# Local attention with values and turned maps as high and low parts side by side, and an uneven dealing of gate products in the first attention stage

## The chip, the cores and the metric

One Trainium2 chip, all 8 cores, each with its own tokens. Cores 0 to 5 hold the 2048 tokens of the sample in six overlapping runs of 384 tokens, cores 6 and 7 the 512 tokens of the prompt. The cores don't talk to each other. The metric is the device time of the slowest core in microseconds.

## What is computed

One mixer layer over a normalised input, cut to what matters here:

```
h = rms_norm(x); qa, ka, va, za, qb, kb, vb, zb, qc, kc, vc, zc, ga, gb, gc = split(h @ w_in)
A: 4 heads, differential attention over all keys:  a = p0 - lam * p1;  o = a @ v
B: 8 heads, 2-D neighbourhood attention with a learned bias:  p = softmax(q k^T * scale + bias);  o = p @ v
C: 8 query heads on 2 key heads, window of 128, a sink per head:
   p = softmax([q k^T * scale - slope * dist, sink])[:-1];  o = p @ v
m = sigmoid(ga) * proj_a(oa * silu(za)) + sigmoid(gb) * proj_b(ob * silu(zb)) + sigmoid(gc) * proj_c(oc * silu(zc))
y = x + m @ w_out
```

## The kernel before

Each core runs five stages in order, with a barrier of all engines between them: values (`stage_values`), queries and keys (`stage_queries_keys`), attention A over all 16 key tiles (`stage_attend_a`, tiles named aa), the grid attention B (`stage_attend_grid`, gw), the sliding window C (`stage_attend_slide`, sw) and the merge (`stage_merge`, mrg). B and C share `stage_attend_window`.

Exactness comes from splitting. A float32 operand X is held as a high part, X rounded to the type fp32r, in which TensorE makes one pass, and a low part, X minus the high part, also fp32r. ScalarE makes high parts by a copy, GpSimd or VectorE low parts by a subtraction. A product is then high by high, high by low and low by high. Operands kept as plain float32 are multiplied in two recorded passes each: so the maps are turned (a product with the identity) and applied to the values in all three attention stages.

A unit is one head and one tile of 128 of the core's own queries: 12 in A, 24 each in B and C. In B and C a unit does this (line numbers of the profile):

- TensorE: scores of 640 (B, in two banks of 320) or 384 (C) keys, two products each (L1218, L1219).
- VectorE: one instruction adds bias or distance and takes the maximum (L1136), the maximum is negated (L1141), the sum inverted (L1149, in C after adding the sink, L1147).
- ScalarE: the exponent with its sum (L1173), in C the sink's exponent (L1176).
- TensorE turns the map tile by tile into PSUM (L1230), B in groups of 3 and 2 tiles, C in one of 3. ScalarE copies it to SBUF (L1184).
- TensorE applies it: five (B) or three (C) products with the turned map as stationary operand and 64 columns of values as moving operand (L1242). VectorE scales the result by the inverted sum into rows (L1155). After the last unit the rows are turned back (L1264) and copied (L1202).

The order is written by hand, one loop per engine, and each engine's queue is in order. TensorE's step u is: pieces of the gate products, turn of unit u-2, scores of u, apply of u-3. ScalarE's: a gate that ended, exponent of u-1, copy of the turned map u-2. VectorE's: output of u-4, scores of u, inverted sum of u-1. GpSimd makes low parts of weights alone.

The products of the input with the gates' weights fill TensorE's gaps: `JOBS` lists them, 24 products of 384 columns per job (`PRODUCTS`), 0.5 MB of weights each, in a ring of three (`job_helpers`: load, high part L1005, low part L1012, products L1023). `share_out` deals the products of a stage's jobs over its steps by weights: A has 7 jobs, 3 products in each of four pieces per step and none in the last step; the grid has 4 jobs, 72 products in the step ahead of the first scores and then about 0.9 per step; the slide stage has 11 jobs, about 9.4 per step. When a job ends ScalarE copies its gate (`take_gate`, L881 in A, L1188 in B and C), makes the high part of the weights three jobs on and loads those five on.

In A, GpSimd also scales the first map (L803) and VectorE combines the two maps (L836, L839); `begun` says ahead of which unit GpSimd makes which job's low weights. SP issues the loads: in A the tables of distances, the weights 1 to 3, key maps and values; in B the bias of each unit in a ring of five (three of them loaded during A), values in four parts, and each head's keys and queries.

The slide stage loads its first head, its distances and its values itself when it begins.

Of the kernel before, what the change touches and what calls it, by code (L numbers as in the profile page):

```python
# [52 lines left out]
BIAS_AHEAD = 3  # L53
# [15 lines left out]
def bias_tiles(near):  # L69
    w = SEE_B * P  # L70
    return [near[:, n * w:(n + 1) * w] for n in range(BIAS_AHEAD)]

# [32 lines left out]

def token_cols(h, slot):

    own, n = SLOT_AT[slot]
    cols = slice(n * P, (n + 1) * P)
    return (h["q_hi"], h["q_lo"], cols) if own else (h["kv_hi"], h["kv_lo"], cols)  # L110


def stage_values(nc, t, const, h, scratch, ahead):
# [21 lines left out]
    with ExitStack() as ctx:  # L135
        pool = Pool(nc, ctx, "val", const["sems"])
# [38 lines left out]
        acc_ready, copied, stored = pool.sem("acc_ready"), pool.sem("copied"), pool.sems("stored", n_out)  # L175
        block = ctx.enter_context(nc.Block(no_gpsimd_drain=True))
# [330 lines left out]
def stage_queries_keys(nc, t, const, h, scratch, z, z_late, fetch_ahead, ahead):  # L507
# [18 lines left out]
    with ExitStack() as ctx:  # L526
        pool = Pool(nc, ctx, "qk", const["sems"])
# [15 lines left out]
        z_ready = pool.sem("z_ready")  # L543
        block = ctx.enter_context(nc.Block(no_gpsimd_drain=True))
# [179 lines left out]
def stage_attend_a(nc, t, const, h, ring, gates, jobs, near, near_in, maps, ahead, o):  # L724
# [16 lines left out]
    assert len(jobs) * PRODUCTS % (4 * (steps - 1)) == 0 and (steps - 1) % len(jobs) == 0  # L741
    pieces = share_out(jobs, [1] * 4 * (steps - 1) + [0] * 4)
    ending = [ending_jobs(pieces[4 * n:4 * n + 4]) for n in range(steps)]

    begun = [[], [1], [2]] + [[j + 3 for j in ending[n]] for n in range(2, steps)]
    begun[2] += [j + 3 for n in range(2) for j in ending[n]]
    with ExitStack() as ctx:
# [17 lines left out]
        applied, o_done, taken = pool.sem("applied"), pool.sem("o_done"), pool.sem("taken")  # L765
        block = ctx.enter_context(nc.Block(no_gpsimd_drain=True))

        @block.sync
        def _(sp):
            for a in range(H_A):  # L770
                s = a % 2
                for c in range(2):
# [14 lines left out]
                if a == 0:  # L787
                    load_w(sp, 3)
# [71 lines left out]
        def _(act):  # L860
# [23 lines left out]
            for step in range(steps + 1):  # L884
# [10 lines left out]
                if step < 2:  # L895
                    high_w(act, step + 1)
# [154 lines left out]
def stage_attend_window(nc, t, const, tag, h, ring, gates, jobs, o, n_kv, k_name, q_tile, v_name, see, keys, table, sink, first_weight,  # L1051
                        space, ahead=None):
# [10 lines left out]
    n_v = max(n_kv // 2, 1)  # L1063
    n_bank = 2 if w > 512 else 1
# [3 lines left out]
    n_group, n_acc, n_o = len(groups), (1 if w > 512 else 2), (1 if w > 512 else 2)  # L1068
    steps = units + 4
    load_w, high_w, low_w, multiply = job_helpers(t, h, ring)  # L1070
    pieces = share_out(jobs, [first_weight] + [1] * (steps - 1))
    ending = [ending_jobs([piece]) for piece in pieces]
    with ExitStack() as ctx:
        pool = Pool(nc, ctx, tag, const["sems"])

        (k, q_hi, q_lo), n_room = window_operands(space, n_kv, wide)
        k += [pool.sb(f"k{s}", [P, wide], F32R)[:] for s in range(n_room, n_kv)]
        v = pool.sb("v", [P, keys, n_kv * HD])
        prob = [pool.sb(f"prob{s}", [P, w]) for s in range(4)]
        turned = [pool.sb(f"turned{s}", [P, w]) for s in range(2)]  # L1080
        stat = [pool.sb(f"stat{s}", [P, 6]) for s in range(8)]
        tick = pool.sb("tick", [P, 1])
        o_rows = pool.sb("o_rows", [P, OWN, H_B * HD])
        score = [pool.ps(f"score{s}", [P, bank_w]) for s in range(2)]
        turn = [pool.ps(f"turn{s}", [P, 512]) for s in range(2)]
        o_ps = [pool.ps(f"o_ps{s}", [P, 512]) for s in range(n_o)]
        acc = [pool.ps(f"acc{s}", [P, TQ]) for s in range(n_acc)]

        head_in, v_in = ([ahead] if ahead else [pool.sem("head_in")]) + pool.sems("head_in", H_B - 1), pool.sems("v_in", n_v)
        scored, masked, max_ready = pool.sem("scored"), pool.sem("masked"), pool.sem("max_ready")  # L1090
        exp_done, sum_done, inv = pool.sem("exp_done"), pool.sem("sum_done"), pool.sem("inv")
        turn_done, turn_read = pool.sem("turn_done"), pool.sem("turn_read")
        applied, o_done, taken = pool.sem("applied"), pool.sem("o_done"), pool.sem("taken")
        back_done, back_read = pool.sem("back_done"), pool.sem("back_read")
# [4 lines left out]
        def _(sp):  # L1099
            def load_v(part):  # L1100
                cols = slice(part * n_kv * HD // n_v, (part + 1) * n_kv * HD // n_v)
                sp.dma_start(v[:, :, cols], t[v_name][:, :, cols].rearrange("n p c -> p n c")).then_inc(v_in[part], 16)
# [6 lines left out]
            if not ahead:  # L1109
                load_one(0)  # L1110
            table["load"](sp, 0, masked)
            table["load"](sp, 1, masked)
            load_v(0)
            for u in range(2, units):
                if 0 < u // OWN < n_v and u % OWN == 0:
                    load_v(u // OWN)
                if u % OWN == 2 and u // OWN + 1 < H_B:
                    load_one(u // OWN + 1)
                table["load"](sp, u, masked)

        @block.gpsimd
        def _(pool_e):
            for j in range(jobs[0] + 3, jobs[-1] + 4):
                low_w(pool_e, j)

        @block.vector
        def _(dve):
            def scores_of(u):
                a, st = u // OWN, stat[u % 8]
                dve.wait_ge(scored, u + 1)  # L1130
                if u >= 4:
                    dve.wait_ge(turn_done, n_group * (u - 3))
# [3 lines left out]
                dve.tensor_tensor_reduce(out=halves(prob[u % 4][:]), in0=halves(score[u % 2][:])[:, :, 0:part_w],  # L1136
# [14 lines left out]
            def take_output(u):  # L1151
                a, i = u // OWN, u % OWN
                dve.wait_ge(applied, u + 1)
                dve.wait_ge(inv, u + 1)
                dve.tensor_scalar(o_rows[:, i, a * HD:(a + 1) * HD], o_ps[u % n_o][:, 0:HD], stat[u % 8][:, 4:5], None,  # L1155
# [608 lines left out]
```

## Time and profile before

| | us |
|---|---|
| median of three runs | 895.54 (893.51 to 937.75) |
| the profiled execution, its own time | 898.33 |
| its span, core 4 (slowest) | 896.6 |
| spans of the other cores | 864.9 to 889.3 |
| TensorE busy on core 4 | 839.3 (94%) |
| VectorE, ScalarE, GpSimd busy | 485.0, 414.3, 304.4 |

The profile is of one execution on all cores; a view is of core 4 unless it says otherwise. PE is TensorE's products, PEld its weight loads, DVE VectorE, ACT ScalarE, POOL GpSimd, SP the queue that issues most transfers. Times are from the start of the core's span. Matmuls are pipelined, so the time from the start of one to the start of the next, and not the duration, says what one costs in a stream. PEclk is the granted share of TensorE's full clock of 2.4 GHz.

### The profile page before, as it was taken

The numbers are of one execution on the slowest core, as the hardware profiler recorded it, in microseconds if no ns is written. First come the engines' busy times: TensorE is split into PE (matmuls) and PEld (weight loads), VectorE is DVE, ScalarE is ACT, GpSimd is POOL, SyncE is SP. The second block draws the span as 40 slices with busy tenths as digits, with TensorE's granted clock in tenths as the row PEclk, the third lists the DMA queues.
The fourth block names the chain that finished last, engine by engine and source line by source line (L and its number), as shares of the span: only waits on it lengthen the run. The fifth ranks groups of instructions, "written<-read, shape, count | busy, mean of one in ns | idle before, by whom it ended". The sixth has DMA issues, their size and how long they took to land. (4 is left out here: it accounts for less than half of the span.)

```text
span 896.6 us, 13169 instructions; the slowest of 8 cores (864.9 to 896.6 us)
## 1 busy us (share of the span) xinstructions
PE 839.3 (94%) x4906; PEld 793.0 (88%) x4906; DVE 485.0 (54%) x896; ACT 414.3 (46%) x794; POOL 304.4 (34%) x170
## 2 busy tenths in 40 slices
PE   5999999899999999987999999889998999999996
PEld 3788789899999999986899898889988998899986
DVE  3655422147888888947755655105434564846721
ACT  4443320035444555534555555335554666773420
POOL 4100040215335354644434333130012233447761
PEclk8999999899999999997788888799999999999998
DMA  6444243115355364499917250179918222234543
GB/s 190 136 142 139 91 121 118 68 67 128 110 161 140 105 189 159 125 265 301 242 44 181 62 161 24 48 200 276 238 55 240 78 71 92 72 93 123 150 154 115
DMA packets 64945, 122.72 MB, mean 137 GB/s; under 512 B 7281, under 2 KB 40305, under 8 KB 63474
## 3 DMA queue, kind: packets, MB, share of 16 engines
q1 hardware_dynamic: 61570, 109.82, 43.3%
q10 hardware_dynamic: 3312, 12.06, 4.5%
q8 instruction: 40, 0.66, 0.3%
q14 instruction: 23, 0.19, 0.1%
HBM read 96.49 MB, written 25.36 MB: 136 GB/s over the span
## 5 line engine op out<-in xcount | busy, mean ns | idle before, releaser
L1012 POOL TENSOR_TENSOR keep_turns<-keep_x,keep_turns 128x1024 fp32r<-128x1024 f32 (+1 forms) x43 | 89.5, 2083 | 168.8 <-ACT keep_turns L1005 168.7
L664 DVE RECIPROCAL qk_qk<-qk_qk 128x384 f32<-128x384 f32 (+3 forms) x47 | 113.4, 2413 | 21.6 <-ACT qk_qk L621 21.6
L502 POOL TENSOR_TENSOR early_lo<-keep_x,early_hi 128x1024 fp32r<-128x1024 f32 x25 | 60.0, 2399 | 79.2 <-ACT early_hi L498 79.2
L803 POOL TENSOR_TENSOR aa_prob<-aa_prob,aa_stat 128x2048 f32<-128x2048 f32 x12 | 43.2, 3601 | 87.9 <-DVE aa_stat L854 87.9
L587 POOL TENSOR_TENSOR qk_qk_lo<-qk_qk,qk_qk_hi 128x384 fp32r<-128x384 f32 (+3 forms) x47 | 46.1, 981 | 78.7 <-ACT qk_qk_hi L629 78.7
L692 PE MATMUL qk_acc<-keep_turns,early_hi 128*128 128x416 f32 (+2 forms) x208 | 68.6, 330 | 3.6 <-PEq L135 3.6
L693 PE MATMUL qk_acc<-early_kv_lo,early_hi 128*128 128x416 f32 (+2 forms) x208 | 68.6, 330 | 0.0
L694 PE MATMUL qk_acc<-keep_turns,early_lo 128*128 128x416 f32 (+2 forms) x208 | 68.5, 329 | 0.0
L692 PE MATMUL qk_acc<-keep_q_hi,early_hi 128*128 128x384 f32 x200 | 67.1, 336 | 0.8 <-DVE qk_qk L666 0.6
L693 PE MATMUL qk_acc<-keep_q_lo,early_hi 128*128 128x384 f32 x200 | 66.9, 334 | 0.0
L694 PE MATMUL qk_acc<-keep_q_hi,early_lo 128*128 128x384 f32 x200 | 66.9, 334 | 0.0
L945 PE MATMUL aa_o_ps<-aa_turned,aa_v 128*128 128x128 f32 x384 | 61.6, 316 | 4.2 <-ACT keep_o_a L877 4.2
L945 PEld LDWEIGHTS aa_o_ps<-aa_turned,aa_v 128*128 128x128 f32 x384 | 59.6, 229 | 6.3 <-issue 5.7
L422 PE MATMUL val_pair<-early_hi,keep_turns 128*128 128x512 f32 (+1 forms) x152 | 59.3, 390 | 3.0 <-POOL early_lo L308 1.5
L611 ACT ACTIVATE keep_z_early<-qk_acc 128x384 f32<-128x384 f32 (+3 forms) x47 | 22.2, 473 | 85.4 <-PE qk_acc L694 78.9
L872 ACT ACTIVATE aa_turned<-aa_turn 128x512 f32<-128x512 f32 x48 | 28.5, 597 | 70.6 <-PE aa_turn L934 70.2
L1012 POOL TENSOR_TENSOR keep_turns<-keep_w_raw,keep_turns 128x1024 fp32r<-128x1024 f32 (+1 forms) x21 | 42.0, 1999 | 48.0 <-ACT keep_turns L1005 48.0
L423 PE MATMUL val_pair<-early_lo,keep_turns 128*128 128x512 f32 (+1 forms) x152 | 57.7, 380 | 0.0
L424 PE MATMUL val_pair<-early_hi,early_kv_lo 128*128 128x512 f32 (+1 forms) x152 | 57.6, 379 | 0.0
L821 DVE CUSTOM_DVE_ANT_0 aa_prob<-aa_score,aa_dist 128x1024 f32<-128x1024 f32 x32 | 39.1, 1221 | 32.9 <-issue 32.8
L922 PE MATMUL aa_score<-keep_turns 128*128 128x512 f32 x96 | 46.8, 488 | 10.1 <-DVE aa_stat L821 5.6
L1005 ACT ACTIVATE keep_turns<-keep_x 128x1024 fp32r<-128x1024 f32 (+1 forms) x43 | 38.6, 897 | 38.1 <-PE mrg_acc L1023 28.5
(195 smaller groups left out, 2250.6 us busy)
## 6 DMA issues: line engine op xcount, KB each, us to landing
keep_x<-in_w_qk SPq DMA_DIRECT2D x25, 512.0 KB, 5.1
keep_turns<-q SPq DMA_DIRECT2D x96, 96.0 KB, 6.1
keep_turns<-k_a SPq DMA_DIRECT2D x16, 512.0 KB, 7.5
keep_x<-in_w_mrg ACTq DMA_DIRECT2D x15, 512.0 KB, 3.9
keep_x<-in_x SPq DMA_DIRECT2D x12, 512.0 KB, 3.7
keep_x<-in_w_mrg SPq DMA_DIRECT2D x12, 512.0 KB, 4.5
keep_near<-in_bias_b SPq DMA_DIRECT2D x15, 320.0 KB, 8.2
v_a<-val_v_out SPq DMA_DIRECT2D x16, 256.0 KB, 2.7
```

The source lines that it names most:

```text
L422: pe.matmul(out, hi[:, k, cols], w_hi[:, k, w], start=(k == 0), stop=False)
L423: pe.matmul(out, hi[:, k, cols], w_lo[:, k, w], start=False, stop=False)
L424: last = pe.matmul(out, lo[:, k, cols], w_hi[:, k, w], start=False, stop=(k == KD - 1))
L502: pool_e.tensor_tensor(w_lo[n % n_w], w_raw[n % 2], w_hi[n % n_w].bitcast(F32), ALU.subtract).then_inc(w_low, 1)
L587: pool_e.tensor_tensor(qk_lo[m % 2][:, 0:w], qk[m % 2][:, 0:w], qk_hi[m % 2][:, 0:w].bitcast(F32), ALU.subtract).then_inc(lo_ready, 1)
L664: dve.reciprocal(r[:, 0:w], r[:, 0:w]).then_inc(inv_ready, 1)
L692: pe.matmul(out, w_hi[s][:, k, :], hi[:, k, cols], start=(k == 0), stop=False)
L693: pe.matmul(out, w_hi[s][:, k, :], lo[:, k, cols], start=False, stop=False)
L694: last = pe.matmul(out, w_lo[s][:, k, :], hi[:, k, cols], start=False, stop=(k == KD - 1))
L922: pe.matmul(score[n % 2][:, b:b + 512], q_hi[s][:, rows], k[s][:, cols], start=True, stop=False)
L945: last = pe.matmul(o_ps[:], v[u // OWN % 2][:, m, :], turned[u % 2][:, m, :], start=(m == 0), stop=(m == KEYS_A - 1))
L1012: pool_e.tensor_tensor(w_lo[j % n][:, 0:ks, :], raw[j % n][:, 0:ks, :], w_hi[j % n][:, 0:ks, :].bitcast(F32), ALU.subtract).then_inc(w_low, 1)
```

## The change

It rewrites the body of `stage_attend_window`, moves some loads, and deals the gate products anew.

- The turned map is kept as high and low part side by side (256 columns per key tile): ScalarE makes the high part from PSUM, VectorE the low part. The values are kept as high and low part side by side as well, 128 stationary columns; ScalarE and GpSimd make them, in four parts (B) or one (C). Applying is one product of 256 moving columns per key tile, with the values as stationary operand. The result holds four blocks, of which three are added up: ScalarE copies all from PSUM, VectorE adds two blocks, GpSimd adds the third into `o`. No turning back is left.
- The map is normalised by GpSimd before it is turned, with the inverted sum.
- The turn of a unit moves from step u+2 to u+3, apply from u+3 to u+4; five map buffers instead of four.
- Products are dealt by lists: the grid 2, 22, 24, 24 and then 1 per step; the slide stage 3, 15, 15, 15, 12, then 8 per step, and 10, 10, 12, 12 at the end; A 6 per piece in the first three steps and 2 per piece after.
- Six biases are held and all loaded during A; the slide stage's first head and distances are loaded at the end of the grid's list of loads.
- Semaphores of the first two stages are cleared at the start of the second and third stage.

The core of the diff:

```diff
@@ stage_attend_a
-    pieces = share_out(jobs, [1] * 4 * (steps - 1) + [0] * 4)
+    shares = [6] * 12 + [2] * (4 * steps - 12)
+    pieces = share_out(jobs, shares)
     ending = [ending_jobs(pieces[4 * n:4 * n + 4]) for n in range(steps)]
-    begun = [[], [1], [2]] + [[j + 3 for j in ending[n]] for n in range(2, steps)]
-    begun[2] += [j + 3 for n in range(2) for j in ending[n]]
+    begun = [[1], [2]] + [[] for n in range(steps - 1)]
+    for n in range(steps):
+        begun[n + 1] += [j + 3 for j in ending[n]]
...
-                        load_w(sp, c + 1)
+                        load_w(sp, 2 * c + 1)
+                        if c == 0:
+                            load_w(sp, 2)
                         sp.dma_start(dist[c + 1], t["dist_a"][:, c + 1, :]).then_inc(dist_in[c + 1], 16)
...
-                if a == 0:
-                    load_w(sp, 3)
...
-                if step < 2:
-                    high_w(act, step + 1)
+                if step == 0:
+                    high_w(act, 1)
+                    high_w(act, 2)
@@ stage_attend_window, GpSimd
-            for j in range(jobs[0] + 3, jobs[-1] + 4):
-                low_w(pool_e, j)
+            for step in range(steps + 1):
+                if 0 < step < steps:
+                    for j in ending[step - 1]:
+                        low_w(pool_e, j + 3)
+                        pool_e.wait_ge(ring["w_low"], j + 4)
+                if 2 <= step < units + 2:
+                    normalise(step - 2)
+                for part in range(n_v):
+                    if step == 3 + part * per_v:
+                        low_values(part)
+                        pool_e.wait_ge(v_low, len(low_at) * (part + 1))
+                if step >= 6:
+                    pool_e.wait_ge(scaled, min(step - 1, units))
+                    add_output(step - 6)
+                    pool_e.wait_ge(o_done, step - 5)
@@ VectorE
+            def low_turned(u):
+                for n, tiles in enumerate(groups):
+                    g, at = n_group * u + n, slice(tiles[0], tiles[-1] + 1)
+                    dve.wait_ge(turn_high, g + 1)
+                    dve.tensor_tensor(turned[u % 2][:, at, 1, :], turn[g % 2][:, 0:len(tiles), :],
+                                      turned[u % 2][:, at, 0, :].bitcast(F32), ALU.subtract).then_inc(turn_low, 1)
...
-                if step >= 4:
-                    take_output(step - 4)
+                if step >= 5:
+                    sum_output(step - 5)
+                if 3 <= step < units + 3:
+                    low_turned(step - 3)
                 if step < units:
                     scores_of(step)
                 if 1 <= step <= units:
                     invert_sum(step - 1)
@@ ScalarE
+                if u >= 5:
+                    copy_output(u - 5)
                 if 1 <= u <= units:
                     exponent(u - 1)
-                if 2 <= u < units + 2:
-                    take_turned(u - 2)
+                for part in range(n_v):
+                    if step == 3 + part * per_v:
+                        high_values(part)
+                if 3 <= u < units + 3:
+                    high_turned(u - 3)
@@ TensorE
             def turn_map(u):
-                pe.wait_ge(exp_done, per_exp * (u + 1))
+                pe.wait_ge(scaled, u + 1)
...
             def apply(u):
...
+                pe.wait_ge(turn_low, n_group * (u + 1))
                 if u >= n_o:
-                    pe.wait_ge(o_done, u - n_o + 1)
+                    pe.wait_ge(out_added, u - n_o + 1)
                 for n in range(see):
-                    last = pe.matmul(o_ps[u % n_o][:, 0:HD], turned[u % 2][:, n * P:(n + 1) * P], v[:, i + n, cols],
+                    last = pe.matmul(o_ps[u % n_o][:], v[part % n_ring][:, i + n, side, places, :].rearrange("p a c -> p (a c)"),
+                                     turned[u % 2][:, n, :, :].rearrange("p a c -> p (a c)"),
                                      start=(n == 0), stop=(n == see - 1))
...
-                if 2 <= u < units + 2:
-                    turn_map(u - 2)
+                if 3 <= u < units + 3:
+                    turn_map(u - 3)
                 if 0 <= u < units:
                     scores(u)
-                if u >= 3:
-                    apply(u - 3)
+                if u >= 4:
+                    apply(u - 4)
@@ the stages' calls
-        stage_attend_window(nc, t, const, "gw", h, ring, gates, jobs, o, H_B, "k_b", 4, "v_b", SEE_B, KEYS_B, table, False, 81, space_r, first_in)
+        stage_attend_window(nc, t, const, "gw", h, ring, gates, jobs, o, H_B, "k_b", 4, "v_b", SEE_B, KEYS_B, table, False,
+                            [2, 22, 24, 24] + [1] * 23 + [0, 1], space_r, first_in,
+                            None, after)
...
+        stage_attend_window(nc, t, const, "sw", h, ring, gates, jobs, o, KV_C, "k_c", 8, "v_c", SEE_C, KEYS_C, table, True,
+                            [3, 15, 15, 15, 12] + [8] * 20 + [10, 10, 12, 12], space_r,
+                            first_in, first)
```

## Rows read from the trace of the kernel before

**Rows 1.** Spans and mean granted clock of the cores.

```profile
core 0: 867.3 us, clock 0.984
...
core 4: 896.6 us, clock 0.941
```

**Rows 2.** Core 4 by stage (A, grid, slide, merge): length, busy time of each engine, PEclk, DMA.

```profile
404.50:586.40 181.90, 170.31 (x936) 155.85 (x936) 98.70 (x216) 91.00 (x125) 64.45 (x21) 0.79 0.50 130
586.40:669.30 82.90, 77.55 (x565) 74.50 (x565) 32.14 (x144) 45.50 (x107) 9.53 (x4) 0.96 0.78 204
669.30:756.30 87.00, 81.49 (x541) 79.92 (x541) 43.31 (x168) 47.79 (x122) 26.33 (x12) 0.98 0.43 122
756.30:896.60 140.30, 128.41 (x728) 126.07 (x728) 71.02 (x88) 63.58 (x112) 72.08 (x40) 0.98 0.41 117
```

**Rows 3.** TensorE's waits, start of A: total us, times, longest.

```profile
PE aa_score L922 <- DVE aa_stat L821: 5.6, 2, 3.5
```

**Rows 4.** Timeline of grid units: start, duration, engine, line, operation.

```profile
647.85 0.06 DVE L1134 MEMSET gw_tick<- 128x1 f32 x1
...
648.88 0.83 ACT L1173 ACTIVATE gw_prob<-gw_prob,gw_stat 128x640 f32<-128x640 f32 x1 [0.69 <-DVE gw_stat L1141]
...
649.71 0.74 ACT L1184 ACTIVATE gw_turned<-gw_turn 128x384 f32<-128x384 f32 x2
...
655.12 0.06 DVE L1134 MEMSET gw_tick<- 128x1 f32 x1
```

**Rows 5.** TensorE's streams: products (chain), 256 columns, turns, score, passes of apply (timeline).

```profile
769.03 76.98 PE mrg_acc L1023 x444
...
333.64 0.28 PE L692 MATMUL qk_acc<-keep_turns,early_hi 128*128 128x256 f32 x1
333.76 0.28 PE L693 MATMUL qk_acc<-early_kv_lo,early_hi 128*128 128x256 f32 x1
...
651.18 0.62 PEld L1230 LDWEIGHTS gw_turn<-keep_ident,gw_prob 128*128 128x128 f32 x5
...
652.33 0.30 PE L1219 MATMUL gw_score<-gw_k,keep_turns 128*128 128x320 f32 x1
...
652.47 1.00 PE L1242 MATMUL gw_o_ps<-gw_v,gw_turned 128*128 128x64 f32 x8
```

**Rows 6.** Timeline of TensorE, first scores of the slide stage.

```profile
676.22 0.69 PE L1218 MATMUL sw_score<-keep_turns 128*128 128x384 f32 x1 [3.60 <-DMA keep_turns<-q]
```

**Rows 7.** Single lines: count, duration in ns (least, median, most), first and last start.

```profile
L1184 ACT ACTIVATE gw_turned<-gw_turn x48: 370/423/491, 604.6 to 663.8; 128x384 f32<-128x384 f32 x24, 128x256 f32<-128x256 f32 x24
...
L1452 DVE TENSOR_TENSOR keep_near<-mrg_acc,keep_g x24: 556/558/558, 804.4 to 852.3; 128x384 f32<-128x384 f32 x24
...
L803 POOL TENSOR_TENSOR aa_prob<-aa_prob,aa_stat x12: 3600/3602/3603, 413.1 to 554.0; 128x2048 f32<-128x2048 f32 x12
...
L1441 DVE TENSOR_TENSOR mrg_m_lo<-keep_near,mrg_m_hi x8: 544/1524/2364, 816.1 to 857.4; 128x384 fp32r<-128x384 f32 x8
```

**Rows 8.** Timeline of slide units, VectorE and ScalarE.

```profile
711.81 0.28 DVE L1155 TENSOR_SCALAR sw_o_rows<-sw_o_ps,sw_stat 128x64 f32<-128x64 f32 x1
712.02 0.61 DVE L1136 CUSTOM_DVE_ANT_0 sw_prob<-sw_score,slide_dist,keep_sink 128x384 f32<-128x384 f32 x1
...
712.86 0.62 ACT L1173 ACTIVATE sw_prob<-sw_prob,sw_stat 128x384 f32<-128x384 f32 x1 [0.78 <-DVE sw_stat L1141]
...
717.91 0.28 ACT L1176 ACTIVATE sw_stat<-keep_sink,sw_stat 128x1 f32<-128x1 f32 x1
718.09 0.48 ACT L1184 ACTIVATE sw_turned<-sw_turn 128x384 f32<-128x384 f32 x1
```

**Rows 9.** Timeline of ScalarE in A: high weights 3.

```profile
425.94 1.06 ACT L1005 ACTIVATE keep_turns<-keep_x 128x1024 fp32r<-128x1024 f32 x1 [5.43 <-DMA keep_x<-in_w_mrg]
```

**Rows 10.** Core 4, two stretches, columns as in rows 2.

```profile
415.00:425.00 10.00, 6.53 (x26) 5.42 (x25) 9.06 (x19) 4.92 (x6) 6.03 (x3) 0.76 1.00 305
623.00:632.00 9.00, 9.00 (x50) 8.91 (x50) 3.20 (x16) 3.87 (x9) 0.00 (x0) 0.62 1.06 253
```

More of the change, by code:

```diff
@@ L1048, in window_operands, with stage_attend_window @@
     return (k, q[0:2 * H_B:2], q[1:2 * H_B:2]), len(k)
-def stage_attend_window(nc, t, const, tag, h, ring, gates, jobs, o, n_kv, k_name, q_tile, v_name, see, keys, table, sink, first_weight,
-                        space, ahead=None):
+def stage_attend_window(nc, t, const, tag, h, ring, gates, jobs, o, n_kv, k_name, q_tile, v_name, see, keys, table, sink, shares,
+                        space, ahead, first=None, after=None):
     units = H_B * OWN
@@ L1063, in stage_attend_window @@
     n_v = max(n_kv // 2, 1)
+    per_v = units // n_v
+    n_ring = min(n_v, 2)
+    n_place = 2 if per_kv == 1 else 3
+    if per_kv == 1:
+        high_at = [(slice(side, side + 1), side) for side in range(2)]
+        low_at = [(slice(side, side + 1), 1 - side) for side in range(2)]
+    else:
+        high_at, low_at = [(slice(0, 2), 0), (slice(0, 2), 2)], [(slice(0, 2), 1)]
     n_bank = 2 if w > 512 else 1
@@ L1067, in stage_attend_window @@
     groups = [range(0, 3), range(3, see)] if w > 512 else [range(see)]
[L1068 to L1069 removed]
+    n_group, n_acc, n_o, n_prob = len(groups), (1 if w > 512 else 2), (1 if w > 512 else 2), 5
+    steps = units + 5
     load_w, high_w, low_w, multiply = job_helpers(t, h, ring)
[L1071 removed]
+    assert len(shares) == steps and sum(shares) == PRODUCTS * len(jobs)
+    pieces = share_out(jobs, shares)
     ending = [ending_jobs([piece]) for piece in pieces]
+    assert ending[-1] == [jobs[-1]]
     with ExitStack() as ctx:
@@ L1107, in load_one @@
                           own_keys, head_in[a])
-            if not ahead:
-                load_one(0)
             table["load"](sp, 0, masked)
             table["load"](sp, 1, masked)
-            load_v(0)
+            for part in range(n_ring):
+                load_v(part)
             for u in range(2, units):
-                if 0 < u // OWN < n_v and u % OWN == 0:
-                    load_v(u // OWN)
+                if u % per_v == OWN + 2 and u // per_v + n_ring < n_v:
+                    load_v(u // per_v + n_ring)
                 if u % OWN == 2 and u // OWN + 1 < H_B:
@@ L1271, in load_bias, with stage_attend_grid @@
     sp.dma_start(bias[slot], t["bias_b"][u]).then_inc(bias_in[slot], 16)
-def stage_attend_grid(nc, t, const, h, ring, gates, jobs, near, bias_in, space_r, first_in, o):
-    w, slots = SEE_B * P, len(bias_in)
+def stage_attend_grid(nc, t, const, h, ring, gates, jobs, bias, bias_in, space_r, first_in, after, o):
+    slots = len(bias_in)
     with ExitStack() as ctx:
-        pool = Pool(nc, ctx, "grid", const["sems"])
-        bias = bias_tiles(near) + [pool.sb(f"bias{s}", [P, w])[:] for s in range(BIAS_AHEAD, slots)]
         def load(sp, u, masked):
```

180 lines of the change are left out of this document (110 added, 70 removed).

## The prediction

> **What bounds the kernel now.** I read the spans of the cores first, then the stages of the slowest core, then single units of each stage. Core 4 ends last, 29.3 us after core 0 [rows 1]. On core 4 the stages A, grid, slide and merge take 181.9, 82.9, 87.0 and 140.3 us, with TensorE busy 91 to 94% of each and VectorE only 39% of the grid and 50% of the slide stage [rows 2]. So TensorE paces all four. In stage A core 4 was granted 0.79 of the clock; in the others 0.96 to 0.98.
>
> Three stretches matter. At the start of A TensorE twice waits for VectorE, 5.6 us together [rows 3]. In the grid, units follow each other in (655.12 - 647.85) / 3 = 2.42 us [rows 4], which is TensorE's own work: 0.9 product at 76.98 / 444 = 0.173, five turns in 0.62, four scores of 320 columns at 0.14 from start to start (0.56), and ten 64-column passes at 1.00 / 8 = 0.125 (1.25), together 2.6 by these pitches [rows 5], so nothing else sets the pace. The slide stage has 9.4 products per step, 1.63 us, three turns 0.37, two scores 0.35, six passes 0.75: 3.1 us. It opens with 3.60 us of waiting for head 0's queries [rows 6].
>
> **Applying the maps: removed.** The new product has 256 moving columns in the rounded type: 0.12 from start to start (333.64, 333.76, [rows 5]), five of them 0.60 instead of 1.25 per grid unit, three 0.36 instead of 0.75 per slide unit. TensorE's unit becomes 0.17 + 0.62 + 0.56 + 0.60 = 1.95 us in the grid, and 8 products, 1.38 + 0.37 + 0.35 + 0.36 = 2.46 us in the slide stage. The turns back at each stage's end go too (under 2 us a stage).
>
> **Applying the maps: added.** Per unit VectorE gets the low parts of the turned map (two in the grid) and the sum of the output; ScalarE the copy of 256 output columns; GpSimd the normalisation and the last addition. High parts stand where the plain copy stood. VectorE's own work in the grid is then 1.03 to the maximum, 0.15, 0.49 + 0.35 for the low parts and some 0.25 for the sum: 2.3 to 2.6 us. That alone would leave the pace of before. But the written order ties two engines into a ring. In its step VectorE does low_turned(u-2) ahead of scores_of(u+1); ScalarE does exponent(u) ahead of high_turned(u-2). So every unit runs
>
> max(u) -> exp(u) -> high(u-2) -> low(u-2) -> max(u+1),
>
> and nothing in it overlaps. Its price from starts: from the memset to the exponent 648.88 - 647.85 = 1.03; from the exponent to the next activation 649.71 - 648.88 = 0.83 [rows 4]; high part of 384 columns 0.49 [rows 7]; hand-over 0.03 to 0.1; low part of 384 columns 0.558 by the nearest row (L1452, also PSUM with SBUF), of 256 columns 0.12 less by ScalarE's step from 491 to 370 ns, so 0.43 [rows 7]; each less 0.07, since a short VectorE instruction lets the next start 0.07 ahead of its end (711.81 + 0.28 against 712.02, [rows 8]): 0.49 + 0.36. Sum 3.2 us per grid unit, where 2.42 stood. TensorE, 1.95, is under it and so is covered; the copy and the sum (0.37, 0.25) lie in the waits of the ring, and GpSimd's normalisation of 640 columns has a step to spare: 3.60 us for 2048 columns [rows 7] bounds it at 1.13 from below, and I take 1.1 to 1.6.
>
> In the slide stage the ring is (712.86 - 712.02) 0.84 + exponent 0.62 + sink (718.09 - 717.91) 0.18 [rows 8] + 0.49 + 0.03 + 0.49 = 2.65 us. At each job's end ScalarE has a gate (384 columns like the high part, 0.49), and high weights (1.06, [rows 9]), ahead of the copy (0.37) and the exponent: 1.9 us where 0.03 + 0.49 + 0.84 = 1.34 are free, 0.6 late; in the steady part a job ends every third step, so 2.83 us per unit against 3.1.
>
> **Values.** High parts of the grid's values, two activations of 448 columns, 1.0 us together, stand between the exponent and high_turned: three of the four parts lie on the ring, +3.0. The first part and the slide's lie in the fill.
>
> **Grid, sum.** Before, 72 products (12.5 us) stood ahead of the first score, with VectorE idle. Now they stand between the first three: 12.5 + 3 x 0.6 = 14.2 to unit 2; 21 rings, 67.4; drain (three more turned maps at 1.5, normalisation, apply, copy, sum, addition, boundary) 9.1; values 3.0. That is 93.7 against 82.9: +11. Floor: the ring doesn't hold and VectorE's 2.5 does, 14.2 + 52.5 + 9.1 = 76, -7. Ceiling: 3.6 per unit, +19. I take the ring: it follows from the order of the code and each link has a row.
>
> **Slide, sum.** Head 0 and the distances come during the grid: the 3.6 us go. 60 products and four scores 11.8; 20 x 2.83 = 56.6; 44 products 7.6, the last turns and applies 2.5, copy to boundary 2.0: 80.5 against 87.0: -6.5. Floor: TensorE's 2.46 holds, -14. Ceiling: TensorE late at the seven job ends, so that ScalarE waits for the job with the exponent queued behind it, 1.5 more each, +4.
>
> **Stage A.** Three jobs fall into steps 0 to 2 instead of one and a half, 36 products or 6.2 us more at full clock, into a stretch with 5.6 us of waits [rows 3]. Against it: GpSimd now makes weights 1 ahead of normalising unit 0, 2.4 us, and weights 2 and 3 ahead of unit 1; ScalarE's high weights 3 moves up a step and waits for a transfer that now lands behind one table less; it had waited 5.43 us for it (425.94, [rows 9]). So the first combined map comes some 4 us later and part of the wait returns. Then steps have 8 products instead of 12, where TensorE is the bound. I take -3.5; floor -6, ceiling +2.
>
> **GpSimd beside VectorE.** The normalisation would run from about 1.1 to 2.4 or 2.7 us after a unit's masked scores start, the low part from 2.4. If GpSimd held it up, that is up to 0.3 us a unit, +6 in the grid. L1452, with one operand in PSUM, kept to 556 to 558 ns in the merge stage, where GpSimd is busy for half of the time; L1441, with both operands in SBUF, stretched from 544 to 2364 ns [rows 2, 7]. The low part is of the first kind, so I take no hold and leave the 0.3 to the ceiling (3.6 us with 0.1 more for hand-overs).
>
> The Trainium skill ("SBUF — State Buffer", "SBUF: two separate sides") has the rule behind it: GpSimd and a VectorE instruction with two SBUF inputs shut each other out for a whole instruction, one with a PSUM input is free. By that rule the sum has no such 6 us, and the slide's L1147, both of whose inputs are in SBUF, is held by up to a normalisation, inside the wait that the ring leaves VectorE. The two rows agree with it.
>
> **Small edits.** Clearing stale semaphores is GpSimd's at two boundaries, bias six deep, values in a ring of two, one low weight moved to the merge stage: 0, within 1 us either way; the bias loads have 3.2 us a unit now. SP's wait for low values (parts 2 and 3) holds bias transfers queued behind it; the six buffers cover that, and if not it is 1 to 2 us.
>
> **Total.** -3.5 + 11 - 6.5 = +1 on the execution's own 898.33 (896.6 span and 1.7 around it): 899.3. It stood 2.8 above the median 895.54, so 896.5 in terms of the median.
>
> **Rivals.**
> 1. The ring gives way to plain occupancy (an engine that runs ahead, links shorter than rows say). For: VectorE is idle over half of both stages. Against: the written order. Grid -7, slide -14, A -6 with it: 871. Chance 0.12.
> 2. TensorE's clock. Now it idles 1.2 us in each grid unit. Where it was busy 6.5 of 10 us early in A its clock stood at 0.76, and in the grid, too, it fell once, to 0.62 over 9 us [rows 10]. With all of TensorE's unit doubled at 1.2 GHz it is 3.9 us, over the ring of 3.2; turns and 64-column passes are bound by weight loads and stretch less, so 3.5 is nearer: 21 x 0.3 = +6, 905. Against: the scores and applies are never more than 1.3 us apart. Chance 0.08.
> 3. Slower. Core 4's A had a granted clock of 0.79 where the grid had 0.96 [rows 2], which is up to 170.3 x (1 - 0.79 / 0.96) = 30 us. The change packs TensorE denser just where it set in. If the level holds on into the merge stage (140 us, TensorE busy 128.4 us) that is 128.4 x (0.98 / 0.79 - 1) = 31, less some 6 for the time in which it now waits: +25, 924. It decides if the merge stage's clock is under 0.9 on the slowest core. Chance 0.11.
> 4. The uneven dealing gives nothing or loses 2, the rest as forecast: 903 to 905 on the execution's own time. Chance 0.08.
>
> **How the numbers follow.** The forecast has 0.61: 896.5, by its own terms 886 to 907. A measurement here can tell about 2% (18 us) from no change. Rivals 2 and 4 are within that, rival 1 is faster, 3 slower; the tails of the forecast (ring under 2.8 or over 3.8 us) add 0.01 each. Faster 0.13, same 0.75, slower 0.12. For 8 in 10 the range goes from 876, into rival 1, to 914, into rival 3.
>
> **What would show it.** Grid units 3.2 us apart with VectorE waiting for ScalarE's high part and ScalarE for the maximum, and TensorE idle about 1.2 us each; grid 94, slide 80 to 81; A 3 to 4 us shorter with its first wait nearly gone; a wait of TensorE for GpSimd would be against me. Wrong is the forecast if units are under 2.8 us or the slide stage isn't shorter.

## The result and the profile after

The changed kernel takes 905.92 us (median, from 903.92) against 895.02 (from 889.92) for the kernel before: ratio 1.0133, 95% interval 1.0096 to 1.0171. These medians are of all ten executions of each; the ratio is of the fast ones alone, without those in which the cores of a die show a lower clock and take some per cent longer (up to 979.68 us). The profiled execution took 906.07 us. The ratio lies within 2%, but two large parts cancel in it. The cores with the longest and the shortest span:

```profile
core 0: 904.3 us, clock 0.962
...
core 4: 893.5 us, clock 0.965
```

All eight cores now lie within 11 us, where core 4 stood 29 us over core 0 [rows 1]. Core 4 by stage (A, grid, slide, merge), from the stage windows (length, busy us of PE, PEld, DVE, ACT, POOL, PEclk, DMA):

```profile
400.00:555.20 155.20, 143.87 (x937) 131.35 (x937) 98.88 (x216) 90.13 (x125) 62.49 (x21) 0.98 0.59 155
555.20:663.40 108.20, 76.61 (x433) 66.50 (x433) 52.35 (x192) 55.47 (x136) 58.73 (x61) 0.87 0.58 164
663.40:752.40 89.00, 75.00 (x456) 70.88 (x456) 53.81 (x192) 54.81 (x144) 58.49 (x60) 0.98 0.35 104
752.40:893.50 141.10, 130.73 (x728) 129.06 (x728) 72.30 (x88) 63.69 (x112) 74.70 (x41) 0.96 0.41 116
```

Beside [rows 2]: A is 26.7 us shorter, the grid 25.3 longer, the slide stage 2.0 longer, the merge the same. TensorE, busy 94% of the grid before, is busy 71% of it; GpSimd went from 9.5 to 58.7 us there.

The 26.7 us of A are mostly the clock. On core 4 A had 0.79, now it has 0.98 (1.00 is 2.4 GHz; 0.79 lies between this and the level of 1.2 GHz). On a core that had its full clock before too, core 0, A went from 161.3 to 156.4 us, the grid from 78.2 to 111.4, the slide stage from 84.9 to 89.3, 32.7 us more in the three together. Its span went from 867.3 to 904.3, but 3.4 of these 37.0 us lie ahead of A: in both profiles A starts near 400 us on one core of each pair (0 and 1, 2 and 3, and so on) and near 404 on the other, and core 0 changed sides. Over the six cores with a full clock before (all but 4 and 5) the span grew by 22.5 to 37.5 us, from 871.2 to 900.8 in the mean. **So the change costs about 30 us on a core that nothing disturbs, and 8 us on the slowest one**, because in the kernel before the slowest core lost some 20 us in A to a clock that no core of the changed kernel's profile met. To read the ratio one has to know that the changed kernel's runs at 903.9 to 906.1 have no core with this low clock (one more, at 913.6, has it on cores 0 and 1), while the kernel before's profiled one has two, and its times there, 889.9 to 896.5, are near those that it shows on other chips with such cores (chips 8 and 12, below).

Units are numbered from 0, and the time of a unit is that from the start of the masked scores (L1207) of the unit ahead of it to the start of its own. One unit of the grid, core 0, from the timeline (start, duration; the wait ahead of it in brackets):

```profile
641.17 0.82 DVE L1207 CUSTOM_DVE_ANT_0 gw_prob<-gw_score,keep_near 128x640 f32<-128x640 f32 x1
...
642.03 0.15 DVE L1212 TENSOR_SCALAR gw_stat<-gw_stat 128x1 f32<-128x1 f32 x1
...
642.22 0.83 ACT L1255 ACTIVATE gw_prob<-gw_prob,gw_stat 128x640 f32<-128x640 f32 x1 [0.76 <-DVE gw_stat L1212]
...
643.04 0.74 ACT L1274 ACTIVATE gw_turned<-gw_turn 128x384 fp32r<-128x384 f32 x2
643.55 0.89 DVE L1226 TENSOR_TENSOR gw_turned<-gw_turn,gw_turned 128x384 fp32r<-128x384 f32 x2 [0.98 <-ACT gw_turned L1274]
...
644.36 0.82 DVE L1207 CUSTOM_DVE_ANT_0 gw_prob<-gw_score,keep_near 128x640 f32<-128x640 f32 x1
```

The ring is there link by link: 1.05 from the masked scores to the exponent, 0.82 to the high part, 0.51 to the low part, 0.81 to the next masked scores, 3.19 in all. VectorE waits for ScalarE's high part and ScalarE for VectorE's maximum, and units that nothing else disturbs follow at 3.19 to 3.21 us all through the grid.

What the sum of the grid lacked stands outside the ring. First, SyncE. From 592.7 us it issues nothing until it may load value part 3, which waits for GpSimd's low values of part 1. Behind that load stand two of keys and four of queries, and only then the bias of unit 11. From the sums of SyncE's waits in the grid (us, times, longest) and the timeline:

```profile
SPq L1135 <- POOL gw_v L1162: 28.6, 2, 15.9
```
```profile
605.42 0.38 SPq L1135 DMA_DIRECT2D gw_v_raw<-v_bc  x1
...
609.65 0.58 SPq L1364 DMA_DIRECT2D keep_bias<-in_bias_b  x1
...
615.11 0.28 DVE L1235 TENSOR_TENSOR gw_out_sum<-gw_o_ps,gw_out_all 64x128 f32<-64x128 f32 x1 [5.59 <-DMA keep_bias<-in_bias_b]
```

Second, GpSimd. Ahead of an output's addition it makes a part's low values, and ScalarE waits for that addition with the exponent queued behind it:

```profile
603.14 2.25 POOL L1162 TENSOR_TENSOR gw_v<-gw_v_raw,gw_v 128x448 fp32r<-128x448 f32 x2
...
605.47 0.45 POOL L1174 TENSOR_TENSOR keep_o_b<-gw_out_sum,gw_out_all 64x128 f32<-64x128 f32 x1
...
606.01 0.38 ACT L1280 ACTIVATE gw_out_all<-gw_o_ps 128x256 f32<-128x256 f32 x1 [2.69 <-POOL keep_o_b L1174]
```

Third, the drain: the last job ends in it, and its gate and high weights stand ahead of an output's copy on ScalarE:

```profile
666.68 0.49 ACT L1284 ACTIVATE keep_g<-gw_acc 128x384 f32<-128x384 f32 x1 [0.86 <-PE gw_acc L1036]
667.07 1.05 ACT L1018 ACTIVATE keep_turns<-keep_x 128x1024 fp32r<-128x1024 f32 x1
668.02 0.38 ACT L1280 ACTIVATE gw_out_all<-gw_o_ps 128x256 f32<-128x256 f32 x1
```

The same stretch opens the slide stage late. Windows of core 0 over the grid's end and the first products behind it (PE busy is the second number, PEclk the one ahead of the DMA share):

```profile
666.00:672.10 6.10, 2.07 (x11) 1.57 (x10) 1.06 (x4) 2.09 (x4) 1.07 (x4) 0.73 0.29 86
672.10:675.50 3.40, 3.40 (x11) 3.40 (x12) 0.00 (x0) 0.00 (x0) 2.34 (x1) 0.50 0.52 137
675.50:678.00 2.50, 2.50 (x16) 2.50 (x15) 0.07 (x2) 0.00 (x0) 0.00 (x0) 0.98 0.77 187
```

TensorE, busy 2.07 of 6.10 us, is at 0.50, the level of 1.2 GHz, when the 18 products ahead of the first score begin; they take 4.8 us (672.08 to 676.91) where 18 x 0.174 are 3.1.

In the slide stage the ring takes 2.63 us, but at each job's end a unit takes 3.41 to 3.49. Timeline, core 0:

```profile
715.09 2.40 POOL L1025 TENSOR_TENSOR keep_turns<-keep_x,keep_turns 128x1024 fp32r<-128x1024 f32 x1
...
715.79 1.72 DVE L1218 TENSOR_TENSOR sw_stat<-sw_stat 128x1 f32<-128x1 f32 x1
...
716.71 0.47 ACT L1274 ACTIVATE sw_turned<-sw_turn 128x384 fp32r<-128x384 f32 x1
...
718.05 0.56 DVE L1226 TENSOR_TENSOR sw_turned<-sw_turn,sw_turned 128x384 fp32r<-128x384 f32 x1
718.53 0.61 DVE L1207 CUSTOM_DVE_ANT_0 sw_prob<-sw_score,keep_slide_dist,keep_sink 128x384 f32<-128x384 f32 x1
```

The addition of the sink, one column that takes 0.15 us elsewhere, takes 1.72 and ends at 717.51; GpSimd's low weights end at 717.49. It stands on VectorE ahead of the low part, whose high part was ready at 717.18. The low part therefore starts 0.87 us late, and that is the 0.83 which such a unit is longer.

### The profile page after: what moved, and what is told of

Read it like the earlier page. It is cut to its first block and busy times, and to the rows that moved or that the text cites. A ratio compares the mean times of both kernels' runs of the same rounds, so it can differ in the third digit from the quotient of the medians.

```text
span 904.3 us, 13117 instructions; the slowest of 8 cores (893.5 to 904.3 us)
## 1 busy us (share of the span) xinstructions
PE 811.9 (90%) x4690; PEld 758.5 (84%) x4690; DVE 516.0 (57%) x968; ACT 430.6 (48%) x846; POOL 386.8 (43%) x275
## 5 line engine op out<-in xcount | busy, mean ns | idle before, releaser
L315 POOL TENSOR_TENSOR early_lo<-val_w_raw,early_hi 128x640 fp32r<-128x640 f32 (+1 forms) x12 | 18.4, 1544 | 110.0 <-ACT early_hi L273 110.0
L958 PE MATMUL aa_o_ps<-aa_turned,aa_v 128*128 128x128 f32 x384 | 50.9, 276 | 2.9 <-ACT keep_o_a L889 2.9
L958 PEld LDWEIGHTS aa_o_ps<-aa_turned,aa_v 128*128 128x128 f32 x384 | 49.2, 191 | 4.4 <-issue 2.6
L935 PE MATMUL aa_score<-keep_turns 128*128 128x512 f32 x96 | 43.0, 448 | 9.4 <-PEq L533 4.9
L876 ACT ACTIVATE aa_prob<-aa_prob,aa_stat 128x2048 f32<-128x2048 f32 x24 | 48.1, 2003 | 6.3 <-DVE aa_stat L840 6.3
```

What stands on the lines that cost most here:

```text
L876: act.activation(p[:], p[:], ACT.Exp, bias=st[:, 4 + c:5 + c], accum_out=st[:, 6 + c:7 + c]).then_inc(exp_done, 1)
L958: last = pe.matmul(o_ps[:], v[u // OWN % 2][:, m, :], turned[u % 2][:, m, :], start=(m == 0), stop=(m == KEYS_A - 1))
```

## The experiments

Stage lengths in us of the profiled executions: A at a full clock (in brackets where the clock was 0.80), grid and slide stage of all cores:

| kernel | A | grid | slide | core spans (full clock in A) |
|---|---|---|---|---|
| before | 159 to 163 (181 to 182) | 78 to 84 | 85 to 87 | 865 to 879 |
| changed | 155 to 157 | 108 to 112 | 89 to 90 | 894 to 904 |
| e1 VectorE's order | 155 to 156 (174 to 177) | 105 to 109 | 84 to 85 | 888 to 892 |
| e11 TensorE's order | 156 to 157 | 111 to 114 | 89 to 90 | 897 to 907 |
| e5 both orders | 155 to 157 | 100 to 105 | 83 to 85 | 881 to 891 |
| e6 values later | 155 to 157 | 103 to 105 | 89 to 90 | 892 to 897 |
| e7 outputs first | 155 to 157 | 108 to 111 | 89 to 91 | 895 to 903 |
| e8 all four | 155 to 157 | 88 to 89 | 83 to 85 | 869 to 873 |
| e12 all, spread | 155 to 157 | 91 to 92 | 84 to 85 | 870 to 879 |

**e1, the ring cut on VectorE.**

```diff
-                if 3 <= step < units + 3:
-                    low_turned(step - 3)
                 if step < units:
                     scores_of(step)
+                if 3 <= step < units + 3:
+                    low_turned(step - 3)
```

> The changed kernel, but VectorE takes a unit's masked scores ahead of the low parts of the map three units back, so that the chain maximum, exponent, high part, low part, next maximum isn't closed by the written order any more. If that ring sets the pace (3.2 us a unit in the grid, 2.63 in the slide stage, as its trace shows), units come 2.4 to 2.6 us apart in the grid (VectorE's own 2.3 to 2.6, ScalarE's 2.2), 2.5 in the slide stage: grid 15 us shorter, slide 6 to 9 us, some 882 to 886 us. If VectorE's, ScalarE's or GpSimd's occupancy sets the pace and the ring only looks like it, units stay at 3.1 to 3.2 and the time at 903 to 906.

Neither theory came out. The grid's units fell to 3.09 to 3.10 us, not to 2.5, and the grid to 105 to 109. The slide stage, with one turned group a unit, lost 5 us where 6 to 9 were expected: its undisturbed units fell to 2.1 us, but those at a job's end grew to 3.9 to 4.1, behind a sink's addition (L1218) of up to 2.33 us. Timeline of a grid unit, core 6:

```profile
617.99 0.82 DVE L1207 CUSTOM_DVE_ANT_0 gw_prob<-gw_score,keep_near 128x640 f32<-128x640 f32 x1
...
618.93 0.88 DVE L1226 TENSOR_TENSOR gw_turned<-gw_turn,gw_turned 128x384 fp32r<-128x384 f32 x2
...
619.62 0.74 PE L1327 MATMUL gw_turn<-keep_ident,gw_prob 128*128 128x128 f32 x5 [1.01 <-DVE gw_turned L1226]
...
620.11 0.39 PE L1316 MATMUL gw_score<-gw_k,keep_turns 128*128 128x320 f32 x1
...
621.01 0.06 DVE L1205 MEMSET gw_tick<- 128x1 f32 x1 [0.81 <-PE gw_score L1317]
621.08 0.82 DVE L1207 CUSTOM_DVE_ANT_0 gw_prob<-gw_score,keep_bias 128x640 f32<-128x640 f32 x1
```

A second closed chain stood 0.1 us below the first: low part, turned map (its second half waits for the turn buffer that the low part frees), scores behind it on TensorE, masked scores, low part. VectorE's last idle time before the masked scores, 0.81 us, is now ended by the scores, not by a high part.

**e11 and e5, TensorE's order alone and with VectorE's.**

```diff
-                if 3 <= u < units + 3:
-                    turn_map(u - 3)
                 if 0 <= u < units:
                     scores(u)
+                if 3 <= u < units + 3:
+                    turn_map(u - 3)
```

> The changed kernel with TensorE's scores ahead of the turned map three units back, and VectorE's order left as it is. The chain maximum, exponent, high part, low part, next maximum isn't touched, so by the theory of the two rings the grid's units stay 3.19 us apart and the slide stage's at 2.63; TensorE's waits move only. If TensorE's order alone set the pace, units fall to 2.5 here too.

Units stayed at 3.19 and 3.20 us, the slide stage's at 2.63, and the grid grew by 2.4 us in the mean of the cores: the first ring isn't touched.

> The ring-cut kernel (masked scores ahead of the low parts on VectorE), and on TensorE the scores of a unit ahead of the turning of the map three units back. The ring cut alone moved the grid's unit from 3.19 to 3.10 us only, and its trace shows a second closed chain of that length: low part, second half of the turned map, scores, masked scores, low part. If that is what took the ring's place, grid units come 2.4 to 2.6 us apart now, VectorE's own 2.5, and the slide stage's 2.5 to 2.7; grid some 92 to 95 us, slide 81 to 84. If an engine's or a port's occupancy sets 3.1, they stay at 3.1.

With both cut, undisturbed units take 2.34 to 3.07 us, so no engine's occupancy held them at 3.1. The forecast of the grid missed, 100 to 105 for 92 to 95: units 6 and 11 became longer than in e1 (8.13 and 7.37 us against 5.80 and 7.08), as the faster units run sooner into the transfers that come late.

**e6, SyncE's value loads four units later.**

```diff
-                if u % per_v == OWN + 2 and u // per_v + n_ring < n_v:
-                    load_v(u // per_v + n_ring)
+                if u % per_v == OWN and u > per_v and u // per_v - 1 + n_ring < n_v:
+                    load_v(u // per_v - 1 + n_ring)
```

> The changed kernel, with SyncE's loads of the grid's value parts 2 and 3, which wait for GpSimd's low values, moved four units back in its list, so that the bias and query transfers behind them no longer stand still. If that wait is what delays them, units 6 and 11 lose their extra 2.6 and 4.6 us and the grid is 5 to 7 us shorter (104 to 106 for 108 to 111). If the DMA engines are the limit, the delay stays or moves to other units and the grid is the same.

Units 6 and 11 fell from 5.8 and 7.8 to 3.48 and 3.19 us, the grid to 103 to 105. The wait was in SyncE's list, not in the DMA engines (busy share 0.62 of the stage either way).

**e7, outputs added ahead of the low values.** On GpSimd, the block with `add_output(step - 6)` moved ahead of the block with `low_values(part)`.

> The changed kernel, with GpSimd's addition of an output ahead of the low values of a part instead of behind them. If the low values (2.25 us a part) in front of it hold up ScalarE's copy of the next output and with it the exponent, units 10, 16 and 22 fall from 4.5 to 3.2 us and the grid is 3 to 4 us shorter. If ScalarE's high values alone make these units long, they stay.

Units 10, 16 and 22 fell from 4.54 to 3.20 us each, 4.0 in all, as expected. The grid gained only 1.4 us in the mean, where 3 to 4 were expected: unit 11 grew to 9.24, as the same transfer was late for a kernel that reached it sooner.

**e8, the four edits together.**

> All four edits at once on the changed kernel: both closed chains cut, values loaded later, outputs added first. If the parts add up (2 x 0.35 us for 21 units, 6 and 4 us in the grid, 6 to 8 in the slide stage) the grid takes 84 to 89 us, the slide stage 81 to 84, and cores at a full clock 865 to 875; the slowest core, if the clock of 0.81 shows in the first stage, 885 to 890. If the transfers or VectorE are the next limit, the grid stays over 92.

The grid (88 to 89 us) and the spans (869 to 873) came as expected, the slide stage at the upper end, 83 to 85 for 81 to 84. The grid of core 0:

```profile
556.70:644.60 87.90, 68.42 (x433) 59.58 (x433) 53.25 (x192) 54.50 (x136) 59.04 (x61) 0.98 0.76 201
```

By the means over the eight cores the grid falls from 110.5 to 88.0 us, by 22.5 us, where alone both orders gave 8, the value loads 7 and the additions 1: each edit left a wait that another one takes away. The time is 877.66 us against 878.42 for the kernel before on the same chip, ratio 0.9992, interval 0.9972 to 1.0011. With TensorE busy 68.4 of 87.9 us, the grid is still longer than before's 78 to 84; its drain, 12.5 us from the last masked scores, is what it was (12.7).

**e12, the same with the grid's products spread.**

```diff
-                            [2, 22, 24, 24] + [1] * 23 + [0, 1], space_r, first_in,
+                            [2, 15, 16, 16] + [2] * 23 + [0, 1], space_r, first_in,
```

> The kernel with all four edits, and the grid's products dealt 2, 15, 16, 16, then two a step, in place of 2, 22, 24, 24, then one a step. TensorE's unit grows from 1.95 to 2.12 us, still under VectorE's 2.5, so the 23 products moved out of the fill save up to 4.0 us there: grid 84 to 85 for 87.9. Against it: two gates and high weights more fall among the units, 1.5 us each on ScalarE, which has 0.3 us a unit free; if they land on the exponent the gain is 1 us or none.

Unit 3 started 14.8 us into the grid instead of 17.2, but the grid grew by 3.4 to 91.3 us, where 84 to 85 were expected. The price wasn't on ScalarE, where it had been expected, but on GpSimd, where a job's low weights met a part's low values:

```profile
612.45 2.23 POOL L1162 TENSOR_TENSOR gw_v<-gw_v_raw,gw_v 128x448 fp32r<-128x448 f32 x2
...
614.75 2.38 POOL L1025 TENSOR_TENSOR keep_turns<-keep_x,keep_turns 128x1024 fp32r<-128x1024 f32 x1
...
617.21 1.25 POOL L1168 TENSOR_TENSOR gw_prob<-gw_prob,gw_stat 128x640 f32<-128x640 f32 x1
...
618.54 0.46 POOL L1174 TENSOR_TENSOR keep_o_b<-gw_out_sum,gw_out_all 64x128 f32<-64x128 f32 x1
619.09 0.38 ACT L1280 ACTIVATE gw_out_all<-gw_o_ps 128x256 f32<-128x256 f32 x1 [4.79 <-POOL keep_o_b L1174]
```

**e2, e3, e4: whose is the low clock of stage A?** e2 is the kernel before with the dealing of A alone (the diff's hunks in the first attention stage), e3 the changed kernel with those hunks undone, e4 the kernel before unchanged.

> The kernel before with the uneven dealing of products in the first attention stage alone. The dealing itself takes about 5 us off that stage on cores at a full clock (156 for 161). If the clock of 0.81 that cores 4 and 5 got in that stage goes with the even dealing, it vanishes here: all cores at 865 to 875, and the time falls by 20 us or more, to about 873. If that clock belongs to the chip or to the rest of the kernel before, cores 4 and 5 keep it and the time is 889 to 893.

> The changed kernel with the products of the first attention stage dealt evenly again; the local stages stay as changed. If the low clock of cores 4 and 5 goes with the even dealing, it is back: first stage 181 on these cores, 925 to 930 us in all. If it goes with something else that the change took away, no core has it: first stage 160 to 162, time 909 to 911 (the changed kernel's plus the 5 us of the dealing).

> The kernel before once more, unchanged, on this chip. If the clock of 0.81 in the first attention stage is a property of the kernel, two cores again take 181 us there and the others 160, and the time is 893 to 897. If it was chance in one execution or a property of the other chip, no core or other cores show it.

All three ran on one chip, 12. Stage A of e4, cores 4 and 7:

```profile
403.60:584.20 180.60, 168.69 (x936) 154.30 (x937) 98.62 (x216) 91.26 (x125) 64.50 (x21) 0.80 0.50 130
```
```profile
400.80:562.00 161.20, 147.25 (x936) 133.71 (x937) 98.91 (x216) 90.54 (x125) 64.57 (x21) 0.96 0.56 145
```

In e4 it was six cores, 0 to 5, where the first profile had two: always both cores of a pair (0 and 1, 2 and 3, and so on). In e3 six again, A 179 to 181, 930.65 us in all, ratio 1.0367 (1.0302 to 1.0432). But e2 kept it on four cores, here core 4:

```profile
405.80:581.80 176.00, 166.56 (x937) 153.56 (x937) 98.89 (x216) 91.19 (x125) 62.55 (x21) 0.80 0.50 131
```

So the even dealing alone isn't the cause, and of e2's two expectations the 873 fell and the 889 to 893 came: 892.3 in the profiled execution, 890.3 at the lowest, 899.0 in the median of four. What the dealing itself is worth stood: 155 to 157 for 159 to 163 at a full clock, 4 to 5 us.

**e9, e10: the same on other chips.**

> The changed kernel once more, unchanged, beside the kernel before. The local stages do not know of the chip: grid 108 to 112, slide 89 to 90, and cores at a full clock 893 to 904. If the change is 30 us longer in the local stages and gives 5 back in the first, it is 903 to 906 here; beside it the kernel before is 895 to 897 where two or more cores of it get 0.81 in the first stage, and 876 to 880 where none does, so the ratio is 1.01 or 1.03 by the chip alone.

> The uneven dealing alone on the kernel before, once more. First stage 155 to 157 for 159 to 163 at a full clock, the rest as before: 5 us less than the kernel before in runs without the clock of 0.81, so 871 to 874 where that one has 876 to 880. If the gain of the first stage is given back in the grid, as its units then start elsewhere, the time is that of the kernel before.

On chip 8 the changed kernel took 904.0 and 905.2 us, and 919 where cores 2 and 3 got the low clock; the kernel before took 893.2 to 894.3 at best, in each of its seven runs with a pair at the low clock; e10 took 891.4 and 892.6, again with one pair each, so its forecast of 871 to 874 fell, though its six undisturbed cores had spans of 861 to 871. The other executions, 945.5 us in e9 and 906.4 and 910.2 in e10, had a pair of cores lower still, at a mean clock of 0.89 to 0.92. On chip 15, where e5 to e8 ran, the kernel before had no such pair in 12 of 13 runs and took 878.42 us; e7, a hair faster than the changed kernel in the grid, took 904.9 beside it, 1.030. That is the nearest to a ratio of like with like; the changed kernel itself wasn't run on chip 15. Over chips 8 and 12 a mean clock under 0.955, those far below it included, was on 48 of 76 pairs of cores with the even dealing (the kernel before and e3), and on 38 of 100 with the uneven one (e1, e2, e9 to e12): on chip 12 on 35 of 48 against 21 of 40, on chip 8 on 13 of 28 against 17 of 60, unevenly spread over kernels (15 of 24 in e1, 4 of 16 in e9). That speaks for a part of the dealing in it and doesn't settle it.

e10's profile shows that the low clock doesn't belong to stage A. Windows of core 0, which has A at 156.9 us and yet a span 20 us over that of the others:

```profile
160.00:180.00 20.00, 16.36 (x97) 16.00 (x96) 1.65 (x2) 2.12 (x2) 4.77 (x2) 0.91 0.19 61
180.00:200.00 20.00, 20.00 (x99) 19.95 (x98) 7.21 (x7) 7.51 (x13) 3.44 (x2) 0.85 0.17 56
200.00:340.00 140.00, 140.00 (x702) 140.00 (x701) 102.02 (x82) 60.66 (x120) 55.72 (x40) 0.81 0.40 124
340.00:360.00 20.00, 20.00 (x135) 20.00 (x134) 16.42 (x15) 10.54 (x22) 9.23 (x8) 0.95 0.46 145
360.00:380.00 20.00, 20.00 (x137) 20.00 (x136) 18.34 (x15) 11.84 (x25) 13.11 (x9) 1.00 0.41 132
```

Here it came in the stage ahead, with TensorE busy without a gap, held 0.81 for some 150 us, and went.

## Why the prediction came out as it did

The time, 905.92, is within the range (876 to 914), 9.4 us over the 896.5. The steps behind it didn't all hold; on core 4, for which it was made, three large errors came out at nothing, by luck: A -23.2 against the forecast, the grid +14.5, the slide stage +8.5. By its own sign the forecast is wrong in one point: it was to be wrong if the slide stage wasn't shorter, and that stage is longer on the profile's core 4 (+2.0) and on core 0 (+4.4).

- **Ring.** Right in place, links and size: 3.19 for 3.2, 2.63 for 2.65. That nothing else would pace the stage without it was wrong: e1 shows a second chain at 3.10, which the prediction hadn't written down.
- **Grid, sum (+11; measured +25.3 on core 4, +33.2 on core 0).** The sum 93.7 is 17.7 short of core 0's 111.4. Term by term there: fill to unit 2 15.2 for 14.2 (+1.0); unit 3 +1.6; SyncE's value loads 2.6 at unit 6 and 4.6 at unit 11 (+7.2), where the small edits had "1 to 2 us" (e6: up to 7); GpSimd's low values ahead of the additions 3 x 1.35 (+4.0), not in the sum at all (e7); unit 13 +0.3; drain 12.7 for 9.1 (+3.6). They add up to 17.7. High values, 3.0 forecast, measured 2.8 (3 x 0.93).
- **Slide stage (-6.5; measured +2.0 on core 4, +4.4 on core 0).** 89.3 for 80.5. Unit 3 starts 16.9 us in for 11.8 (+5.1): 18 products at 0.50 of the clock (+1.7), then two jobs' gates, high weights and the high values (1.35) on ScalarE ahead of the exponents. Twenty units cost 59.1 for 56.6 (+2.5), the tail 13.2 for 12.1 (+1.1).
- **Job ends in the slide stage.** Forecast: 0.6 us by ScalarE's gate and high weights. Measured: 0.83 by the sink's addition, plus 0.2 in the unit behind. The prediction did say that L1147 would be held by GpSimd "inside the wait that the ring leaves VectorE"; it thought of a normalisation (0.83), and it was the low weights (2.40), longer than that wait.
- **Low parts not held by GpSimd.** Right: L1226 takes 0.89 for two, 0.56 for one in the slide stage, with GpSimd busy beside it. 0.56 is also the row that the prediction started from (L1452 [rows 7]).
- **Stage A (-3.5; -4.9 on core 0).** Right as a term. But the first wait isn't "nearly gone": of TensorE's 5.6 us of waits for VectorE [rows 3] one of 4.5 is left on core 4, so most of the gain lies elsewhere (view of TensorE's waits at A's start):

```profile
PE aa_score L935 <- DVE aa_stat L833: 4.5, 1, 4.5
```

  Wrong was what it stood on: core 4's A was taken as 181.9 less 3.5, as if the 0.79 would stay. It was 155.2.
- **Rivals.** 1 (the ring gives way): no. 2 (TensorE's clock in the grid): it fell in the grid, 0.87 for 0.96 on core 4, but cost the units almost nothing there, and 1.7 us at the slide stage's opening, which the rival didn't name. On core 0 it was at 0.50 from 616 to 620 us, after the wait for unit 11's bias. TensorE's own unit, from one product (616.74) to the next (620.26), took 3.52 us then, which is the rival's 3.5. Unit 12 kept its 3.21 us; unit 13 took 3.47, as ScalarE's copy waited for an apply of 1.27 us (0.76 at the full clock). Window and timeline of core 0:

```profile
616.00:620.00 4.00, 4.00 (x19) 3.92 (x19) 2.95 (x11) 1.88 (x5) 1.71 (x2) 0.50 1.04 221
```
```profile
619.20 1.27 PE L1342 MATMUL gw_o_ps<-gw_turned,gw_v 128*128 128x256 f32 x5
...
620.50 0.39 ACT L1280 ACTIVATE gw_out_all<-gw_o_ps 128x256 f32<-128x256 f32 x1 [1.64 <-PE gw_o_ps L1342]
```

  3 (the low clock holds on into the merge): the mechanism of the low clock was the right thing to look at, the sign wrong; it was absent. 4: no, the dealing gave 5.

The forecast that the change comes out even was therefore right for another reason, and by luck: about 30 us lost on an undisturbed core, against the 25 us by which core 4 of the kernel before (896.6) stood over the mean of its undisturbed cores (871.2). Had the profile of before been read for such a core, the same stage lengths would have given +7.6 on core 0 (A -3.5, grid 93.7 for 78.2, slide 80.5 for 84.9). Measured in these three stages were +32.7 there, so the error of 25 us would have shown at once.

## What to carry to other kernels

Cut one ring of waits and the next may be 0.1 us below it: list every closed chain with its price, those through buffers (a turn buffer freed by the low part) too, before promising what a cut gives. Small repeated jobs of a side engine (low values, low weights, value loads in SyncE's list) cost little by their duration and much by what is queued behind them; ask of each which instruction stands next on its engine and who waits for that. And split a kernel's time by core before comparing: a slowest core with a lower clock than its neighbours carries a loss that isn't the kernel's.

## What the chip showed that was not expected

The low clock of 0.81 is no property of a stage. It comes on both cores of a pair, costs them some 20 us, and shows in each of the 15 runs of the kernel before on chips 8 and 12 and in one of 13 on chip 15. In e10 it held for about 150 us with TensorE busy throughout, so no idle time set it off there. What decides it stays open.

A one-column addition on VectorE with both inputs in SBUF took 1.72 us instead of 0.15 and ended within 0.02 us of GpSimd's low weights; over the slide stage the 24 of them came to 14.5 us, 10.9 more than 24 x 0.15. That it costs the unit 0.83 us is read from the trace; taking it away was not tried. In e1, where the low part stands ahead of it, it still held VectorE, and units at a job's end took 3.9 to 4.1 us. The Trainium skill ("SBUF — State Buffer", "SBUF: two separate sides") has the rule that such a pair excludes each other for a whole instruction; the rows agree with it, and so does the low part, which reads PSUM and kept its 0.56.
